# Folding the stick-breaking carry into one softplus row, key slices split first, norm weights beside x

**Profiler page.** The page is one execution under the profiler, slowest core; times in us unless marked ns, Lnnn a source line. Parts: engine busy times, 40 slices in busy tenths (PEclk is TensorE's granted clock), DMA queues, the critical chain, the costliest instruction groups (busy, mean ns, idle before and its releaser), DMA issues.

```text
span 387.4 us, 6911 instructions; the slowest of 8 cores (386.4 to 387.4 us)
## 1 busy us (share of the span) xinstructions
PE 377.0 (97%) x2904; PEld 348.5 (90%) x2904; DVE 198.9 (51%) x432; ACT 123.5 (32%) x230; POOL 61.1 (16%) x102
## 2 busy tenths in 40 slices
PE   8999989999999999999999999999999999999993
PEld 8888868888899998988899999989999999999992
DVE  2881879920128568777675534240755555530003
ACT  3670131020223354634563630035433323330000
POOL 3322721000231011244521000013000000000000
PEclk9999999999999999999999999999999999999997
DMA  5779511491283319989866499995988986659801
GB/s 167 263 299 331 153 48 36 110 288 37 85 271 106 116 54 283 318 163 188 309 218 200 130 150 254 347 323 201 292 271 294 305 289 218 235 210 295 294 4 55
DMA packets 11758, 79.50 MB, mean 205 GB/s; under 512 B 2592, under 2 KB 3744, under 8 KB 7248
## 3 DMA queue, kind: packets, MB, share of 16 engines
q1 hardware_dynamic: 7776, 74.74, 61.5%
q10 hardware_dynamic: 3296, 2.56, 4.1%
q0 software_dynamic: 656, 1.76, 1.3%
HBM read 77.82 MB, written 1.24 MB: 204 GB/s over the span
## 4 chain that ended last, share of the span: by engine, by line
PE 65%; issue 14%; DVE 7%; DMA 7%; POOL 3%; ACT 2%; SPq 1%; POOLq 0%; DVEq 0%; ACTq 0%
PE ps L1185 21%; PE ps L976 14%; PE ps L957 12%; PE ps L1201 10%; DMA ring<-w_in 4%; PE ps L1167 4%; DMA x_raw<-x_keys 3%; POOL soft_hi L433 2%; DVE w_lo L620 2%; DVE x_lo L626 1%; PE ps L1075 1%; PE ps L1047 1%; DVE sq_sum L634 1%; PE ps L1065 1%; DVE sub L822 1%
## 5 line engine op out<-in xcount | busy, mean ns | idle before, releaser
L1185 PE MATMUL ps<-h,ring 128*128 128x131 f32 x704 | 80.2, 275 | 0.3 <-ACT h L587 0.3
L1185 PEld LDWEIGHTS ps<-h,ring 128*128 128x128 f32 x704 | 79.8, 189 | 0.7 <-issue 0.5
L976 PE MATMUL ps<-h,ring 128*128 128x131 f32 (+2 forms) x640 | 79.7, 280 | 0.0
L976 PEld LDWEIGHTS ps<-h,ring 128*128 128x128 f32 x640 | 74.8, 189 | 4.0 <-issue 2.1
L1201 PE MATMUL ps<-g_t,ring 128*128 128x129 f32 x352 | 39.5, 274 | 0.0
L1201 PEld LDWEIGHTS ps<-g_t,ring 128*128 128x128 f32 x352 | 39.4, 191 | 0.0
L599 ACT ACTIVATE conv<-up_x,conv_p 128x131 f32<-128x131 f32 x44 | 19.5, 491 | 47.8 <-DVE up_x L853 47.8
L863 DVE SCALAR_TENSOR_TENSOR conv<-up_x,conv_p,conv 128x131 f32<-128x131 f32 x88 | 27.4, 352 | 14.0 <-ACT conv L599 13.2
L433 POOL TENSOR_SCALAR soft_hi<-soft 128x520 fp32r<-128x520 f32 x16 | 15.0, 935 | 79.8 <-DVE soft L775 79.8
L542 ACT ACTIVATE soft<-zb 128x520 f32<-128x520 f32 x16 | 10.2, 639 | 51.7 <-DVE zb L735 51.7
L957 PE MATMUL ps<-w_lo,x_hi 128*128 128x512 f32 x64 | 25.3, 396 | 0.0
(11 more groups left out here) (186 smaller groups left out, 546.2 us busy)
## 6 DMA issues: line engine op xcount, KB each, us to landing
ring<-w_in SPq DMA_DIRECT2D x11, 2048.0 KB, 15.9
ring<-w_up SPq DMA_DIRECT2D x11, 2048.0 KB, 10.6
ring<-w_dn SPq DMA_DIRECT2D x8, 1408.0 KB, 8.5
ring<-w_br SPq DMA_DIRECT2D x3, 2048.0 KB, 10.2
ring<-w_out SPq DMA_DIRECT2D x2, 2048.0 KB, 12.6
x_raw<-x_keys SPq DMA_DIRECT2D x7, 513.0 KB, 9.3
ring<-w_key SPq DMA_DIRECT2D x8, 256.0 KB, 9.4
x_str<-x_keys ACTq DMA_DIRECT2D x1, 524.0 KB, 14.5
```

What stands on the lines that cost most here:

```text
L976: t = M(out, w[:, k, ct * P:(ct + 1) * P], x[:, k, cols], start=(k == 0), stop=(k == count - 1))
L1185: t = M(tiles(UP_BANKS[n % 4], 2, NQ)[:, i, :], panel(p, KT)[:, k, (2 * (n % 2) + i) * P:(2 * (n % 2) + i + 1) * P], h2[:, k, :], start=(k ...
```

**Old kernel.**

| | before |
|---|---|
| median of three runs | 390.09 us |
| all three | 389.02, 390.09, 450.53 us |
| the profiled execution's own time | 389.15 us |
| its span | 387.4 us |
| TensorE busy | 377.0 us, 97% |
| weight loads busy | 348.5 us, 90% |
| VectorE busy | 198.9 us, 51% |
| ScalarE busy | 123.5 us, 32% |
| GpSimd busy | 61.1 us, 16% |
| DMA | 79.50 MB, mean 205 GB/s |
| granted TensorE clock, eight cores | 0.994 to 0.998 |

**Reference program.**

```python
h = rms_norm(x, g_mix_pre)
a, u, v, q, k, vv, gates = jnp.split(h @ w_in, IN_SPLITS, axis=-1)
...
z = jnp.einsum('bqhd,bkhd->bhqk', q, k) * SB_SCALE + bias[None, :, None, None]
mask = kpos[None, :] < qpos[:, None]
log_rest = jnp.where(mask, jax.nn.log_sigmoid(-z), 0.0)
after = lax.cumsum(log_rest, axis=3, reverse=True) - log_rest
a = jnp.where(mask, jnp.exp(jax.nn.log_sigmoid(z) + after), 0.0)
out = jnp.einsum('bhqk,bkhd->bqhd', a, v)
```

**Patch.** The carry is no longer a row added by `pick` in the third and later blocks of a group (j of 2 and more). It is subtracted from one row of the block's softplus, row 32 (`LATEST`), before that is split and summed. For this the host swaps tokens 32 and 127 in the first six key blocks, so that row 32 holds the latest key of the block, and `swap_tri` is the triangular matrix with these rows and columns exchanged. The step's first row of scores without bias (`score_row`) is kept so that the carry can be read out. In the list of splits the eight key slices now stand before the eight value slices. The first norm's weights arrive as a column ahead of each x slice, and the load of all norm weights moves behind the keys. The constant matmuls at the start fall from 19 to 10 calls (38 to 20 instructions).

```diff
-    x_keys = dram("x_keys", [KT, P, TK])
+    x_keys = dram("x_keys", [KT, P, 1 + TK])
...
-            sp.dma_start(gains[:, :, :], norms).then_inc(id_in, 16)
...
-                    sp.dma_start(x_raw[k % len(x_raw)][:, :], x_keys[k]).then_inc(x_in[k], 16)
+                    sp.dma_start(x_gain[k % len(x_raw)][:, :], x_keys[k]).then_inc(x_in[k], 16)
...
+            act.dma_start(gains[:, :, :], norms).then_inc(id_in, 16)
...
                 if (i + 1) % NT:
                     act.wait_ge(carry_raw, carried(i + 1))
+                if (i + 1) % NT == 1:
                     act.wait_ge(rows_zero, 2 * ((i + 1) // NT) + 2)
-                    A(carry[(i + 1) % 2][0:1, :, :, :], carry_row[:, :, :, :], ACT.Copy).then_inc(carry_hi, 1)
+                    A(carry[(i + 1) % 2][0:1, :, :, :], carry_row[0:1, :, :, :], ACT.Copy).then_inc(carry_hi, 1)
                 A(flat(probs[i % 3][:, :, :, :]), scores(i), ACT.Exp).then_inc(a_made, 1)
...
-                if k in (5, 6):
-                    weights_left(W_VV, k - 5)
 
             rs2 = rs_key[:, 0:NKEY].rearrange("p (a b) -> p a b", a=2)
             dve.wait_ge(sqhi_made, 1)
             V.tensor_tensor(sq_lo[:, :], sq_sum[:, :], sq_hi[:, :].bitcast(F32), ALU.subtract).then_inc(sqlo_made, 1)
-            for k in range(2, KT - 1):
+            for k in range(KT - 1):
...
+            V.tensor_scalar(keep[:, :], ident[:, P - 1:P], -1.0, 1.0, ALU.mult, ALU.add).then_inc(keep_made, 1)
+            V.tensor_copy(swap_tri[:, 0:LATEST], neg_tri[:, 0:LATEST].bitcast(F32)).then_inc(swap_made, 1)
+            V.tensor_scalar(swap_tri[:, LATEST:LATEST + 1], neg_tri[:, 0:1].bitcast(F32), 0.0, None, ALU.mult).then_inc(swap_made, 1)
+            V.tensor_copy(swap_tri[:, P - 1:P], neg_tri[:, LATEST:LATEST + 1].bitcast(F32)).then_inc(swap_made, 1)
+            dve.wait_ge(keep_made, 1)
+            V.tensor_scalar(swap_tri[:, LATEST + 1:P - 1], neg_tri[:, LATEST + 1:P - 1].bitcast(F32), keep[:, 0:1], None, ALU.mult
+                            ).then_inc(swap_made, 1)
+            dve.wait_ge(swap_made, 4)
+            V.tensor_copy(swap_tri[LATEST:LATEST + 1, :], neg_ones[LATEST:LATEST + 1, :].bitcast(F32)).then_inc(turned, 1)
...
-                if j:
+                if j == 1:
                     dve.wait_ge(cum_ps, i)
-                    V.tensor_tensor(flat(carry_row[:, :, :, :]), scores(i - 1)[0:1], flat(zb[(i - 1) % 3][0:1, :, :, :]), ALU.subtract
+                    V.tensor_tensor(flat(carry_row[0:1, :, :, :]), scores(i - 1)[0:1], flat(zb[(i - 1) % 3][0:1, :, :, :]), ALU.subtract
+                                    ).then_inc(carry_raw, 1)
+                elif j > 1:
+                    dve.wait_ge(cum_ps, i)
+                    dve.wait_ge(score_row_made, folds(i))
+                    dve.wait_ge(sp_made, i)
+                    V.tensor_tensor(flat(carry_row[LATEST:LATEST + 1, :, :, :]), scores(i - 1)[0:1], flat(score_row[0:1, :, :, :]), ALU.subtract
                                     ).then_inc(carry_raw, 1)
...
-                V.scalar_tensor_tensor(s, zb[i % 3][:, :, :, :], 0.0, s, ALU.max, ALU.add).then_inc(sp_made, 1)
-                if j:
-                    dve.wait_ge(carry_hi, carried(i))
-                    V.tensor_tensor(carry[i % 2][32:33, :, :, :], carry_row[:, :, :, :], carry[i % 2][0:1, :, :, :].bitcast(F32),
+                V.scalar_tensor_tensor(s, zb[i % 3][:, :, :, :], 0.0, s, ALU.max, ALU.add).then_inc(sp_made if j < 2 else soft_raw, 1)
+                if j > 1:
+                    dve.wait_ge(carry_raw, carried(i))
+                    dve.wait_ge(soft_raw, folds(i))
+                    V.tensor_tensor(s[LATEST:LATEST + 1], s[LATEST:LATEST + 1], carry_row[LATEST:LATEST + 1, :, :, :], ALU.subtract
+                                    ).then_inc(sp_made, 1)
+                if 1 <= j < NT - 1:
+                    dve.wait_ge(carry_raw, carried(i))
+                    dve.wait_ge(zb_made, i + 1)
+                    V.tensor_tensor(score_row[0:1, :, :, :], zb[i % 3][0:1, :, :, :], bias_t[0:1, g, :, :, :], ALU.subtract
+                                    ).then_inc(score_row_made, 1)
+                if j == 1:
+                    dve.wait_ge(carry_hi, g + 1)
+                    V.tensor_tensor(carry[i % 2][32:33, :, :, :], carry_row[0:1, :, :, :], carry[i % 2][0:1, :, :, :].bitcast(F32),
                                     ALU.subtract).then_inc(carry_lo, 1)
...
-                pe.wait_ge(bias_lo, 2 * g + min(j, 1) + 1)
-                pe.wait_ge(rows_zero, 2 * g + min(j, 1) + 1)
-                if j:
-                    pe.wait_ge(carry_lo, carried(i))
-                for hh in range(2):
-                    M(scores(i)[:, hh, :], pick[:, :], flat(carry[i % 2][:, :, :, :])[:, hh, :], start=False, stop=False,
-                      skip_group_check=True)
+                if j < 2:
+                    pe.wait_ge(bias_lo, 2 * g + j + 1)
+                    pe.wait_ge(rows_zero, 2 * g + j + 1)
+                    if j:
+                        pe.wait_ge(carry_lo, g + 1)
+                    for hh in range(2):
+                        M(scores(i)[:, hh, :], pick[:, :], flat(carry[i % 2][:, :, :, :])[:, hh, :], start=False, stop=False,
+                          skip_group_check=True)
+                elif i == 2:
+                    pe.wait_ge(turned, 1)
                 pe.wait_ge(splo_made, i + 1)
                 for part in (soft_hi, soft_lo):
                     for hh in range(2):
-                        t = M(scores(i)[:, hh, :], neg_tri[:, :], flat(part[i % 2][:, :, :, :])[:, hh, :], start=False,
+                        t = M(scores(i)[:, hh, :], (neg_tri if j < 2 else swap_tri)[:, :], flat(part[i % 2][:, :, :, :])[:, hh, :], start=False,
...
-WARM_START, WARM_NORM = 19, 10
+WARM_START, WARM_NORM = 10, 10
 CARRY_ROWS = (0, 32, 64, 96)
+LATEST = 32
...
+def folds(i):
+
+    g, j = divmod(i, NT)
+    return (NT - 2) * g + j - 1
...
-SPLITS = [(W_K, k) for k in range(6)] + [(W_VV, 0), (W_K, 6), (W_VV, 1), (W_K, 7)] + [(W_VV, k) for k in range(2, KT)]
+SPLITS = [(p, k) for p in (W_K, W_VV) for k in range(KT)]
...
+        order = np.arange(NKEY + HALO)
+        for j in range(NT - 2):
+            order[[j * P + LATEST, j * P + P - 1]] = order[[j * P + P - 1, j * P + LATEST]]
```

More of the change, by code:

```diff
@@ L185, in build @@
         s_x = ExitStack()
-        x_raw = [sb(f"x_raw{i}", [P, TK], F32, s_x) for i in range(4)]
+        x_gain = [sb(f"x_raw{i}", [P, 1 + TK], F32, s_x) for i in range(4)]
         x_sq = [sb(f"x_sq{i}", [P, TK], F32, s_x) for i in range(3)]
         sq_sum = sb("sq_sum", [P, TK], F32, s_x)
+        x_raw = [t[:, 1:1 + TK] for t in x_gain]
         s_x.close()
@@ L219, in build @@
         carry = [sb(f"carry{i}", [P, 2, 2, NA], F32R, s_mix) for i in range(2)]
-        carry_row = sb("carry_row", [1, 2, 2, NA], F32, s_mix)
+        carry_row, score_row = (sb(n, [P, 2, 2, NA], F32, s_mix) for n in ("carry_row", "score_row"))
+        swap_tri = sb("swap_tri", [P, P], F32R, s_mix)
+        keep = sb("keep", [P, 1], F32, s_mix)
         bias_t = sb("bias_t", [P, 2, 2, 2, NA], F32, s_mix)
@@ L267, in build @@
         page_in = [sem(f"page_in{i}") for i in range(2 * NPG)]
-        (params_in, sqhi_made, sqlo_made, rowhi_made, rowlo_made, pick_zero, pick_made, rows_zero, bias_hi, bias_lo, carry_raw, carry_hi, carry_lo, x_late, k_first, k_sum_made, sel_made, before_in, before_ps, before_made, vsg_made, pages_in, v_sum_made, k_raw, sq_added, stream_in, id_in, consts, masks, sq_made,
+        (params_in, score_row_made, soft_raw, turned, keep_made, swap_made, sqhi_made, sqlo_made, rowhi_made, rowlo_made, pick_zero, pick_made, rows_zero, bias_hi, bias_lo, carry_raw, carry_hi, carry_lo, x_late, k_first, k_sum_made, sel_made, before_in, before_ps, before_made, vsg_made, pages_in, v_sum_made, k_raw, sq_added, stream_in, id_in, consts, masks, sq_made,
          ln_made, rs_made, k_left, v_ps, v_left, q_ps, q_made, qcol_made, bias_made, rows_made, z_ps, zb_made, abs_made,
@@ L275, in build @@
          sphi_made, splo_made, kv_stored, conv_stored, y_made) = (sem(n) for n in (
-            "params_in", "sqhi_made", "sqlo_made", "rowhi_made", "rowlo_made", "pick_zero", "pick_made", "rows_zero", "bias_hi", "bias_lo", "carry_raw", "carry_hi", "carry_lo", "x_late", "k_first", "k_sum_made", "sel_made", "before_in", "before_ps", "before_made", "vsg_made", "pages_in", "v_sum_made", "k_raw", "sq_added", "stream_in", "id_in",
+            "params_in", "score_row_made", "soft_raw", "turned", "keep_made", "swap_made", "sqhi_made", "sqlo_made", "rowhi_made", "rowlo_made", "pick_zero", "pick_made", "rows_zero", "bias_hi", "bias_lo", "carry_raw", "carry_hi", "carry_lo", "x_late", "k_first", "k_sum_made", "sel_made", "before_in", "before_ps", "before_made", "vsg_made", "pages_in", "v_sum_made", "k_raw", "sq_added", "stream_in", "id_in",
```

(22 more changed lines are left out.)

**Forecast.** The prediction took TensorE to bound the kernel. Savings of 3.4, 1.2 and 0.9 us less 2.0 us of added cost made 3.5 us less, so 386.5 us, range 383.5 to 389.5.

**After the run.** Slower: a run takes 0.7% more time than it did.

The kernel after took 391.96 us (median of 8 runs), the kernel before 389.01 us (median of 8): the ratio is 1.007 with a 95% interval of 1.005 to 1.0089. It became slower, by about 2.7 us.

The account below looks back on a forecast made before the run.

Parts of the forecast that it names:

- TensorE bounds the kernel, so what is taken from it comes off the end: Whole kernel: TensorE busy 377.0 of 387.4 us, so work removed shortens the time almost one for one, absent new waits.
- Removed matmuls, 3.4 us: Attention: twelve of sixteen steps lose two `pick` matmuls of 0.33 us, at most 4.0 us, counted as 3.4 us saved.
- Value splits off the path, 1.2 us: Key slices split first: the second key tile's copy no longer queues behind value splits, removing a 1.2 us wait.
- Shorter fill, 0.9 us earlier: Start: with 20 of 38 constant instructions, the first key product starts near 7.4 instead of 8.28 us, saving 0.9 us.
- New work on VectorE, 2 us: Attention: added one-row subtraction, 0.68 us, and second row replacing low carry row; mostly hidden, costing about 2 us in all.
- The way to the other side: Attention: carry lengthens a chain longer than a step; 1.36 us in twelve steps gives 401 us; over 2% slower: 0.04.

**Why the prediction was wrong.**

The forecast was 386.5 us, 3.5 us less than the 390.0 us it started from (eight executions put the kernel before at 389.01); the kernel became 0.7% slower. The main cause is the fold of the carry into the softplus row: its one-row subtraction made the round of VectorE, ScalarE and GpSimd, from one read of the scores to the next (6.25 us), longer than TensorE's step (5.69 us). With the carry as a separate row again and all else changed, late starts included, the slowest core took 387.5 us in place of 390.0, the level of the kernel before (387.4). The attention took 107.4 us before the change. With everything in place but the row subtraction itself left out (so that the result lacks the carry), it took 105.0 us; with it, 109.3 to 110.8; with it done twice, 115.9 to 117.3. A second part is the late start of the slowest core: in the profiled execution it lost 1.7 us there and 1.9 us in the attention against the same core before, and with the long fill put back the slowest of six cores at full clock still took 389.0 us.

**TensorE bounds the kernel, so what is taken from it comes off the end.** Right before the change, where it was idle for 10 us of 387. It stopped being right inside the attention by the change itself: TensorE's shortest steps sank from 5.94 to 5.69 us, while the round of the other engines rose from 5.46 to 6.25 us.

**Removed matmuls, 3.4 us.** Sized too high: the two matmuls with the 0/1 matrix give 0.25 us a step, not 0.28, so 3.0 us in twelve. With the subtraction left out the attention gained 2.4 us (107.4 to 105.0); TensorE's waits for the low part had grown by the other 0.6 us (from 0.4 or 0.5 in one to 1.0 in two).

**Value splits off the path, 1.2 us.** Right by the trace: with only the split order and the x rows changed, the wait for the copy of the second key tile was gone, and the first scores came about 1.4 us earlier. The slowest core went from 387.4 to 386.2 us, by one execution each, which is within what that core moves from one execution to the next.

**Shorter fill, 0.9 us earlier.** Wrong for the core that counts. The forecast took the weights' split as what the first product waits for; in the kernel after it was the first x slice, which came at 4.97 to 7.25 us (4.31 to 5.56 before). On seven cores the first product started at 5.8 to 7.0 us (7.1 to 8.3 us on all eight before), but the core with x at 7.25 us idled for 3.17 us, its granted clock fell to 0.50, and its second key slice began 3.1 us later than before. The time is that of the slowest core, so what the other seven gained did not show. Without the fold, the same short fill left the slowest core at 387.5 us, against 386.2 with the long one (another execution had 385.8, so the size is rough). The long fill had covered the spread in x's arrival: with it no core of any profiled execution waited for x, which came as late as 6.3 us. The Trainium skill's page "TensorE: Matmul & The Clock Gate", in the section on the clock gate, describes a gate that halves the array's clock after idleness and restores it under load; the rows of this core agree, with 0.50 after the 3.17 us without work and 0.94 to 1.00 from 14 us on.

**New work on VectorE, 2 us.** This is the step that failed, and it decides the sign. The forecast judged the added row by slack: in most steps the split is done long before TensorE asks, so a later split is hidden. But that lead is not there afresh in each step. VectorE takes the next scores only after the low part of the last ones, so one step's delay is handed to the next, and the question was the length of a round against TensorE's step. The margin in the shortest steps before was 5.94 - 5.46 = 0.48 us. The row adds 0.79 us to the round and the lost matmuls take 0.25 us off the step, so the margin became 5.69 - 6.25 = -0.56 us. Steps with more independent work for TensorE repay some of it; the rest appears as 4.5 us of waits for the low part in five (1.0 us in two with the subtraction left out). The cost was 4.3 us of attention in place of 2, and 5.8 us on the four cores whose clock fell to 0.50 after the longest wait.

**The way to the other side** was named (a chain longer than a step) and priced at 401 us, as if 1.36 us showed in each of twelve steps. The mechanism was the one that came; the price was too high because of the two rows only the subtraction adds its whole length to the round, because the 0.48 us margin had to be used up first, and because steps with more work for TensorE repay. The second row runs beside the GpSimd rounding and lengthens that from 0.62 to 1.12 us, but the row that it replaced had done the same in eight of the twelve steps.

What stays open: why the first x slice lands late on some cores and not on others (its share of the queue with the first weights, now issued ahead, was not tried alone); the time of a run with both the fold and the long fill, of which only single cores at the full clock were seen (385.7 to 389.0 us in the first profiled execution, 387.0 to 388.4 in the second); and whether the fold would pay with the second row moved away from the rounding.

**What to carry to other kernels.**

When an engine off the path serves the bounding engine in a repeated step, compare the length of its round, from one read to the next read in its program order, with the step, and not its lead in a single step: a lead is used up in a few steps when the round is longer. Taking work from the bounding engine shortens the step and so narrows the same margin from the other side. Filler work ahead of the first input should be sized by the latest input of any core, since the slowest core is the time.

**What the runs showed of the hardware.**

- A VectorE subtraction on one partition of 520 elements took 0.69 us, the subtraction that makes the low softplus part on 128 partitions of 520 elements 0.70 us: a row is as dear as a tile.
- The GpSimd rounding of 128 x 520 elements took 1.11 to 1.13 us where a VectorE operation on two operands of SBUF had started about 0.06 us ahead of it, even on one partition, and 0.61 to 0.63 us where none ran beside it. Where the rounding had started first, by 0.06 us (four steps of the kernel before), it kept its 0.62 us and the VectorE row took 1.10 us in place of 0.69. The Trainium skill's page "SBUF — State Buffer", section "Who interferes with whom", says that such a VectorE instruction and a GpSimd instruction that reads SBUF contend for a shared pair of ports, and that this is an exclusive lock; the 0.5 us more of the GpSimd rounding agree with it.
- The same wait of TensorE, 1.65 to 1.67 us in the attention, was followed by a granted clock of 0.50 on cores 2, 3, 4 and 6 and by no fall on cores 0, 1, 5 and 7. Where it fell, the attention took 1.5 us more.
- A granted clock of 1.00 at the start of a span can mean that the trace has no clock record yet. On core 1 of the kernel after, 1.00 stands from the start on, but the spacing of the constant matmuls falls from 0.21 to 0.11 us at 4.0 us, where the trace's first clock record begins. On two cores of the kernel without the row subtraction, where TensorE idled for 2.1 and 2.2 us behind the 20 constant instructions, the matmuls of the first key slice were spaced 0.43 us apart until 13.6 and 13.8 us and 0.23 us from there on; the first clock record begins there, and 1.00 stands ahead of it too. By the spacing these cores, too, ran at the lower clock; another core idled for 2.4 us and had 0.23 us from its second matmul on. In the kernel before, with 38 constant instructions, the clock records of all eight cores begin by 7.3 us.
